# A two-layer diffusion step on 8 cores: small inputs as one table, loads and background casts in another order, and an expert's gate blocks ahead of its value blocks

**Trace summary.** How to read it: one execution, slowest core, us unless ns; L and a number is a source line. 1 busy time by engine, 2 the same in 40 slices (tenths; PEclk the granted TensorE clock), 3 DMA queues, 4 the chain that set the end, 5 groups by cost and what they waited for, 6 DMA issues and landing times.

```text
span 1885.9 us, 18186 instructions; the slowest of 8 cores (1852.1 to 1885.9 us)
## 1 busy us (share of the span) xinstructions
PE 1421.3 (75%) x6345; PEld 640.2 (34%) x6345; DVE 727.4 (39%) x874; ACT 626.9 (33%) x843; POOL 241.0 (13%) x261
## 2 busy tenths in 40 slices
PE   0477895489999997953429799997372999999890
PEld 0233332233444442431114244433131544444440
DVE  1552898335454553551114144443130112112126
ACT  1312887024101105750000465550180322222222
POOL 0003332200000001100000200000004111111103
PEclk9588997777789897987669899998695999999995
DMA  9669950995786768999994999936916167697507
GB/s 221 184 98 135 118 68 1 180 207 147 161 201 132 174 136 120 131 136 133 137 156 119 119 107 109 143 52 110 180 21 169 38 207 299 219 380 260 209 34 290
DMA packets 136009, 284.71 MB, mean 151 GB/s; under 512 B 21251, under 2 KB 76675, under 8 KB 133104
## 3 DMA queue, kind: packets, MB, share of 16 engines
q0 software_dynamic: 96240, 181.70, 55.8%
q1 hardware_dynamic: 39680, 101.84, 18.3%
HBM read 491.35 MB, written 79.72 MB: 303 GB/s over the span
## 4 chain that ended last, share of the span: by engine, by line
PE 61%; issue 10%; DMA 9%; DVE 7%; another core or an unknown queue 5%; ACT 4%; SPq 3%; POOL 1%; DVEq 0%; ACTq 0%; POOLq 0%
PE ps L507 17%; PE ps L940 10%; PE ps L952 4%; PE ps L598 4%; PE ps L529 4%; DMA wt<-exw_up,ix 4%; PE ps L746 4%; PE ps L642 2%; DMA ring<-l_w_out 2%; PE ps L825 2%; PE ps L827 2%; PE ps L838 2%; SPq L2048 2%; PE ps L840 2%
## 5 line engine op out<-in xcount | busy, mean ns | idle before, releaser
L507 PE MATMUL ps<-h,ring 128*128 128x512 bf16 (+1 forms) x1456 | 369.6, 414 | 34.5 <-DVE ymix L1477 18.5
L940 PE MATMUL ps<-wt,hT 128*128 128x512 bf16 (+1 forms) x1104 | 234.0, 365 | 10.8 <-DMA wt<-exw_up,ix 9.7
L507 PEld LDWEIGHTS ps<-h,ring 128*128 128x128 bf16 (+1 forms) x1456 | 150.2, 104 | 255.5 <-issue 144.3
L1804 DVE TENSOR_TENSOR aexp<-sgm,ps 128x512 bf16<-128x512 f32 (+1 forms) x69 | 44.3, 643 | 274.2 <-PE ps L940 271.3
L940 PEld LDWEIGHTS ps<-wt,hT 128*128 128x128 bf16 x1104 | 106.5, 98 | 117.4 <-issue 18.3
L529 PE MATMUL ps<-ymix,ring 128*128 128x512 bf16 x384 | 94.8, 414 | 51.9 <-DMA ring<-l_w_out 42.4
L1218 ACT ACTIVATE pT<-ps 128x1024 bf16<-128x1024 f32 x96 | 98.4, 1024 | 85.8 <-PE ps L827 85.8
L1311 DVE SCALAR_TENSOR_TENSOR wac<-wsb,siluc,wac 128x1024 f32<-128x1024 f32 x84 | 107.6, 1281 | 42.8 <-DMA wsb<-l_w_mod 37.8
L987 ACT ACTIVATE sq<-x 128x512 bf16<-128x512 f32 x64 | 35.5, 617 | 247.5 <-PE ps L495 97.6
L952 PE MATMUL ps<-wt,aT 128*128 128x512 bf16 x506 | 113.0, 379 | 0.8 <-ACT aT L1249 0.8
L1266 ACT ACTIVATE sgm<-ps 128x512 f32<-128x512 f32 (+1 forms) x69 | 38.8, 562 | 196.8 <-PE ps L940 196.7
(11 more groups left out here) (276 smaller groups left out, 1911.8 us busy)
## 6 DMA issues: line engine op xcount, KB each, us to landing
wsb<-l_w_mod SPq DMA_DIRECT2D x48, 1024.0 KB, 9.0
exw_gate<-l_exp_gate POOLq DMA_DIRECT2D x12, 1408.0 KB, 73.7
exw_up<-l_exp_up POOLq DMA_DIRECT2D x12, 1408.0 KB, 101.6
yrows<-ysb SPq DMA_DIRECT2D x23, 512.0 KB
ring<-l_w_in POOLq DMA_DIRECT2D x11, 1024.0 KB, 17.1
exw_down<-l_exp_down POOLq DMA_DIRECT2D x6, 1536.0 KB, 107.0
exw_down<-l_exp_down POOLq DMA_DIRECT2D x6, 1280.0 KB, 119.4
ring<-l_w_out POOLq DMA_DIRECT2D x8, 768.0 KB, 35.9
```

The costliest lines, as they stand in the source:

```text
L507: i = mm(out[0:M, :], v[:, kc, col:col + M], H(kc, hh), start=(kc == 0), stop=(kc == 7))
L940: i = mm(PS[v % 2 * 2 + k][:, 0:w], hT[s % 2][:, kc * 128:(kc + 1) * 128], ex(s, (EXG, EXU)[k] + (kc * 1408 + c0) * 2, w), start=(kc == 0) ...
L1804: tt_(out=at_[s % 2][:, c0:c0 + w], in0=sgm[w_ % 3][:, 0:w], in1=PS[w_ % 2 * 2 + 1][:, 0:w], op=ALU.mult).then_inc(*sig("am", (s, b)))
```

**Starting point.**

| | before |
|---|---|
| time, median of 3 (lowest, highest) | 1877.29 us (1876.77, 1880.37) |
| profiled execution | 1886.98 us, span of its slowest core 1885.9 us |
| spans of the 8 cores | 1852.1 to 1885.9 us |
| granted TensorE clock, mean of each core | 0.867 to 0.891 of full speed |
| PE, DVE, ACT, POOL busy on that core | 1421.3, 727.4, 626.9, 241.0 us |
| DMA queues of GpSimd and of SyncE | 181.70 MB at 55.8%, 101.84 MB at 18.3% of 16 engines' span |

**Reference program.**

```python
def even_mixer(h, h0, ...):            # layer 0
    u = h @ w_in                       # 1024 x 3584
    y_a = b_g * dwconv(c_g * x_a, conv_a, 1, 1)
    xc = dwconv(x_b, lru_conv_w, 2, 1) + lru_conv_b
    hf = rglru_dir(xc, wa[0], ba[0], wi[0], bi[0], lam[0], h0f, False)   # recurrence, both directions
    hb = rglru_dir(xc, wa[1], ba[1], wi[1], bi[1], lam[1], h0b, True)
    y = concat([y_a, (hf + hb) * gelu(gate)]) @ w_out                   # 1536 x 1024

def odd_mixer(h, ctx, ...):            # layer 1
    u = h @ w_in                       # latent q and kv, rope key, 3 x 512 for the long convolution
    y_c = attend(q, k, v)              # 8 heads, keys of 512 cached and 1024 own tokens
    y_d = x0 * long_conv(x1 * vv, hyena_filter(...), hy_bias)           # by matrices Fk, Fz and iF
    y = concat([y_c, y_d]) @ w_out

def moe_swiglu(h, w_router, b_router, e_gate, e_up, e_down):   # top 2 of 8 experts, width 1408
    ...
    act = silu(ht @ e_gate[e]) * (ht @ e_up[e]) * gates[..., None]
    out = act @ e_down[e]              # summed over the chosen experts

for layer in range(2):
    m = split(silu(c) @ w_mod + b_mod, 6)          # shifts, scales and gates of the layer
    x = x + m[2] * mixer(modulate(rmsnorm(x, n1), m[0], m[1]))
    x = x + m[5] * ffn(modulate(rmsnorm(x, n2), m[3], m[4]))   # dense SwiGLU 2816, then the experts
y = rmsnorm(x, final_norm)
```

**Change tried.**

1. Twenty-two small inputs (and the router's weights) are packed by the host into one table, which one transfer loads first; their own transfers fall away.
2. The modulation weights get seven buffers instead of three for their first seven loads, which are issued behind all of x.
3. The table `upper` is loaded at the start, and TensorE's router part no longer waits for the loads behind the second output projection, of which only `kcst` is left.
4. The four w_out loads of layer 0 are issued in and before the recurrence instead of behind it. Background casts: five before the recurrence as ever, then five in it (were none), four between the dense layer's loads (none), one behind the loads of layer 1's projections (seven), two in the latent stage's part (ten, which went behind it), and nineteen behind the ring loads of attention's weights (fourteen).
5. SyncE issues three pairs of the tables Fk and Fz before the long convolution (was one), the fourth pair and iF behind its start.
6. The row g5 (the last gate, spread over partitions) is prepared by GpSimd before attention's end and spread by TensorE within the router's norm; before, GpSimd and TensorE made it in turns ahead of the row scatter.
7. In a run of an expert TensorE does the three blocks of gates and then those of values, in four single PSUM banks; the gather of the next gate weights is issued after the last gate block, and not after the last value block.

```diff
 LRU recurrence, GpSimd:
+        out_weights(0, 0, 1)
         for j in range(8):
...
-        for q in range(4):
-            load(("wo0", q), wview(W["l0_w_out"], 0, 12, q * 256, 256), 12, 256)
+            if j in (2, 3, 6):
+                out_weights(0, *{2: (1, 2), 3: (2, 3), 6: (3, 4)}[j])
+            if 1 <= j < 6:
+                casts(4 + j, 5 + j)
 ffn(un, ...), GpSimd:
                 load(("fg", un, b), wview(wg, 0, 8, c0 + c, n), 8, n)
                 load(("fu", un, b), wview(wu, 0, 8, c0 + c, n), 8, n)
+                if b == 1:
+                    casts(10 + 2 * un, 11 + 2 * un)
             for q in range(4):
                 load(("fd", un, q), wview(wd, c0, 11, q * 256, 256), 11, 256)
+                if q == 0:
+                    casts(11 + 2 * un, 12 + 2 * un)
 Layer 1, GpSimd:
-        casts(5, 12)
+        casts(14, 15)
         fence(pool, "n2", ("act", "dve"))
         g.memset(kr_all[64:128, :], 0.0).then_inc(*sig("krz", 0))
-        fence(pool, "p1", ("pe", "act", "dve"))
-        casts(12, 17)
-        casts(17, 22)
+        casts(15, 17)
+        fence(pool, "p2", ("pe", "act", "dve"))
+        fence(pool, "p1", ("sp",))
+        for i in range(2):
+            g.memset(qr[i][:], 0.0).then_inc(*sig("qrz", i))
         load(("wqn",), wview(W["l1_wq_nope"], 0, 3, 0, 1024), 3, 1024)
         load(("wqr",), wview(W["l1_wq_rope"], 0, 3, 0, 1024), 3, 1024)
         load(("wkn",), wview(W["l1_wk_nope"], 0, 2, 0, 1024), 2, 1024)
         load(("wvv",), wview(W["l1_wv"], 0, 2, 0, 1024), 2, 1024)
-        casts(22, 36)
+        casts(17, 36)
         fence(pool, "p3", ("pe", "act", "dve"))
...
+        out_weights(1, 0, 4)
 Start and tables, SyncE:
-        d(out=cond[:], in_=cond_d).then_inc(*sig("cnd", 0, by=16))
-        d(out=flags[:], in_=pflag_d).then_inc(*sig("cnd", "all", by=16))
+        d(out=consts[:], in_=consts_d).then_inc(*sig("cst", 0, by=16))
         for c in range(8):
             d(out=x[:, c, :], in_=xv[:, c, :]).then_inc(*sig("xin%d" % c, 0, by=16))
-            if c in (1, 3, 5):
-                mod_weights(c // 2, c // 2 + 1)
...
-        for i, (t, src) in enumerate(consts):
-            d(out=t[:], in_=src).then_inc(*sig("cst", i, ("cst", "all"), by=16))
-        mod_weights(3, 12)
+        mod_weights(0, 7)
+        d(out=upper[:], in_=upper_d).then_inc(*sig("ecst", 1, by=16))
+        mod_weights(7, 12)
...
-        tables(0, 1)
+        tables(0, 3)
...
-        tables(1, 4)
+        fence(sp, "p2", ("pe", "act", "dve"))
...
+        tables(3, 4)
 Router, TensorE and GpSimd:
-        pe.wait_ge(*at("ecst", "all"))
+        pe.wait_ge(*at("ecst", 1))
         sumsq(3)
+        pe.wait_ge(*at("g5e", 0))
...
-        pe.wait_ge(*at("g5d", "one"))
-        pair_free(16)
-        for c in range(8):
-            pe.wait_ge(*at("g5d", c))
-            mm(P2[0][:, c * 128:(c + 1) * 128], ones_f[:], g5d[:], start=True, stop=True).then_inc(*sig("g5p", c))
 Runs of experts, TensorE:
-        def slot_gu(s, b):
+        def slot_gu(s, k, b):
             c0, w = FBLK[b]
-            v = 3 * s + b
-            if v >= 2:
-                pe.wait_ge(*at("am", divmod(v - 2, 3)))
-            for k in range(2):
+            u = 6 * s + 3 * k + b
+            if u >= 4:
+                s2, r = divmod(u - 4, 6)
+                pe.wait_ge(*(at("sgm", (s2, r)) if r < 3 else at("am", (s2, r - 3))))
...
-                slot_gu(s, 0)
+                slot_gu(s, 0, 0)
+                slot_gu(s, 0, 1)
             if s:
                 slot_a(s - 1)
             if s < NSLOT:
-                slot_gu(s, 1)
+                slot_gu(s, 0, 2)
+                slot_gu(s, 1, 0)
                 if s + 1 < NSLOT:
                     slot_h(s + 1)
-                slot_gu(s, 2)
+                slot_gu(s, 1, 1)
+                slot_gu(s, 1, 2)
 Runs of experts, GpSimd:
         for s in range(2, NSLOT + 1):
             if s < NSLOT:
+                pool.wait_ge(*at("gup", (s - 2, 2, 0)))
+                gather(s, EXG, "wg%d0" % (s % 2))
                 pool.wait_ge(*at("gup", (s - 2, 2, 1)))
-                gather(s, EXG, "wg%d0" % (s % 2))
                 gather(s, EXU, "wg%d1" % (s % 2))
```

More of the change, by code:

```diff
@@ L116 @@
 FBLK = ((0, 512), (512, 512), (1024, 384))
+CONSTS = {}
+NCONST = 0
+for _n, _w in (("cond", 8), ("flags", 4), ("bmod0", 48), ("bmod1", 48), ("norm1_0", 8), ("norm2_0", 8), ("norm1_1", 8), ("norm2_1", 8), ("conva", 12), ("lcw", 32), ("lcb", 8), ("ba", 16), ("bi", 16), ("lam", 16), ("h0", 16), ("hsw", 36), ("hsb", 12), ("hyb", 4), ("qn_g", 3), ("kvn_g", 2), ("rbias", 1), ("wr", 64)):
+    CONSTS[_n] = (NCONST, NCONST + _w)
+    NCONST += _w
 MODBANK = (2, 2, 7, 7, 7, 5, 5, 5, 5, 5, 5, 5)
@@ L248, in program @@
     ident_bf = m.put("ident_bf", [128, 128], BF16)
-    cond = m.put("cond", [128, 8])
+    consts = m.put("consts", [128, NCONST])
+    (cond, flags, bmod0, bmod1, n00, n10, n01, n11, conva, lcw, lcb, ba, bi, lam, h0, hsw, hsb, hyb, qn_g, kvn_g, rbias,
+     wr) = [consts[:, a:b] for a, b in CONSTS.values()]
+    bmod, nrm = [bmod0, bmod1], [[n00, n10], [n01, n11]]
+    rbias = rbias[0:8, :]
+    wr = wr.rearrange("p (c e) -> p c e", c=8)
+    upper = m.put("upper", [128, 128], BF16)
     siluc = m.put("siluc", [128, 8])
     one1 = m.put("one1", [128, 1])
-    flags = m.put("flags", [128, 4])
-    bmod = [m.put(f"bmod{L}", [128, 48]) for L in range(2)]
     mod = [m.put(f"mod{L}", [128, 48]) for L in range(2)]
-    nrm = [[m.put(f"n{k}_{L}", [128, 8]) for k in range(2)] for L in range(2)]
     gs = [[m.put(f"gs{k}_{L}", [128, 8]) for k in range(2)] for L in range(2)]
-    conva = m.put("conva", [128, 12])
     nconva = m.put("nconva", [128, 12])
-    lcw = m.put("lcw", [128, 32])
     nlcw = m.put("nlcw", [128, 32])
[L261 to L265, removed]
     hba = m.put("hba", [128, 16])
@@ L299, in program @@
     nb = norm_bufs()
+    nb_end = m.cur
     m.cur = base
@@ L337, in program @@
     wac = [m.put(f"wac{i}", [128, 1024]) for i in (1, 0)][::-1]
+    m.cur = wsb0 - 7 * 8192
+    assert m.cur >= nb_end
+    wsb += [m.put(f"wsb{i}", [128, 2, 1024]) for i in range(3, 7)]
     m.cur = base - 12 * 2048
@@ L376, in program @@
     spx = [[m.put(f"sp{i}_{q}", [128, 512]) for q in range(4)] for i in range(2)]
+    qr = [m.put(f"qr{i}", [128, T], BF16) for i in range(2)]
+    rcs = m.put("rcs", [128, T])
+    spx_end = m.cur - 8192
     m.cur = base1
-    rcs = m.put("rcs", [128, T])
-    qr = [m.put(f"qr{i}", [128, T], BF16) for i in range(2)]
     vt = [m.put(f"v{kt}", [128, 1024], BF16) for kt in range(NKT)]
@@ L395, in program @@
     g5row = m.put("g5row", [128, 1024])
+    m.cur = hoff
+    g5d = m.put("g5d", [128, 8, 128])
+    ones_f = m.put("ones_f", [128, 128])
     m.cur = hoff
@@ L496, in sumsq @@
                        stop=(c == 7)).then_inc(*sig("ss", (n, hh, c)))
+            if n == 3:
+                pe.wait_ge(*at("g5d", 7))
+                for c in range(8):
+                    mm(P2[2][:, c * 128:(c + 1) * 128], ones_f[:], g5d[:, c, :], start=True, stop=True).then_inc(
+                        *sig("g5p", c))
             for hh in range(2 if n == 3 else 0):
@@ L929, in ex @@
             return wt[:, o:o + n]
-        def slot_gu(s, b):
+        def slot_gu(s, k, b):
             c0, w = FBLK[b]
-            v = 3 * s + b
-            if v >= 2:
-                pe.wait_ge(*at("am", divmod(v - 2, 3)))
-            for k in range(2):
[L937 to L942, removed]
+            u = 6 * s + 3 * k + b
+            if u >= 4:
+                s2, r = divmod(u - 4, 6)
+                pe.wait_ge(*(at("sgm", (s2, r)) if r < 3 else at("am", (s2, r - 3))))
+            if b == 0:
+                pe.wait_ge(*(at("wg%d%d" % (s % 2, k), s) if s >= 2 else at("ex%s%d" % ("AB"[s], (EXG, EXU)[k]), 0)))
+            for kc in range(8):
+                i = mm(PS[u % 4][:, 0:w], hT[s % 2][:, kc * 128:(kc + 1) * 128],
+                       ex(s, (EXG, EXU)[k] + (kc * 1408 + c0) * 2, w), start=(kc == 0), stop=(kc == 7))
+            i.then_inc(*sig("gup", (s, b, k)))
         def slot_down(s):
@@ L995, in norm @@
             act.wait_ge(*at("gs", (L, k2)))
+            if n == 3:
+                act.wait_ge(*at("g5p", 7))
             for hh in range(2):
@@ L1265, in slot_gate @@
             act.wait_ge(*at("gup", (s, b, 0)))
-            av_(out=sgm[v % 3][:, 0:w], in_=PS[v % 2 * 2][:, 0:w], func=AF.Silu).then_inc(*sig("sgm", (s, b)))
+            av_(out=sgm[v % 3][:, 0:w], in_=PS[(6 * s + b) % 4][:, 0:w], func=AF.Silu).then_inc(*sig("sgm", (s, b)))
         slot_h(0)
@@ L1686, in dve_program @@
         norm(3)
+        dve.wait_ge(*at("g5p", 7))
+        cp(out=g5row[:], in_=P2[2]).then_inc(*sig("g5e", 0))
         dve.wait_ge(*at("ltr", 0))
@@ L1803, in slot_act @@
             dve.wait_ge(*at("gup", (s, b, 1)))
-            tt_(out=at_[s % 2][:, c0:c0 + w], in0=sgm[w_ % 3][:, 0:w], in1=PS[w_ % 2 * 2 + 1][:, 0:w],
```

(69 more changed lines are left out.)

88 lines of the change are left out of this document (24 added, 64 removed).

**Outcome.** The edit saved 8.1% of the run time.

| | before | after |
|---|---|---|
| median (lowest, highest) | 1878.83 us (1876.77, 1882.23) | 1742.62 us (1720.63, 1794.89) |
| ratio, undisturbed runs | | 0.9192, 95% interval 0.9121 to 0.9263 |

In two of the four runs of after one die had a lower clock, which lifts the median; the ratio leaves them out and puts the changed kernel at 0.9192 x 1878.83 = 1727 us. The forecast was 1722, with a range of 1690 to 1768.

The account below looks back on a forecast made before the run. Stretches bound by TensorE were taken to alternate with stretches where it waits for loads, which the change targets. Sum: 1877 - 98 - 40 - 6 - 8 - 42 + 20 + 6, plus about 12: near 1721 us; predicted 1722, between 1690 and 1768.

Parts of the forecast that it names:

- The convolution's waits would go, 98 us: Long convolution: fetching three table pairs before it and starting later casts behind it takes about 98 us off.
- Earlier issue of the tables: Before the long convolution: the first three table pairs fetched ahead, claimed with the later casts as about 98 us off together.
- Moving layer 0's w_out loads would give 40 us: First output projection: w_out loads moved into the recurrence remove TensorE's wait for weights of 42.4 us, 40 us off.
- Nineteen casts ahead of the second w_out loads would cost 20 us in attention: Attention: nineteen casts instead of fourteen ahead of the w_out loads make its projection wait about 20 us.
- 247 us of casts under 250 us of attention: Attention: nineteen casts of 13 us each take 247 us against 182, while attention lasts some 250 us to its projection.
- The router would give 42 us: Router: table upper loaded at the start, 27 us off; g5 out of GpSimd's way before the scatter, perhaps 15 more.
- a backlog would take 12 back: Behind attention: first experts' loads and the row scatter, queued behind the w_out loads, cost about 12 us.
- The new order in the runs of experts would give 8 us: Runs of experts: up weights are needed three gate blocks later, 8 us off.
- The start would give 6 us: Kernel start: DMA engines already full at 0.97, so one table instead of many brings order, not bandwidth: 6 us off.
- casts among the dense layer's loads cost 6: Dense layer: casts placed between its loads cost perhaps 6 us.

**Why the forecast of 1722 us was right, and where its terms were off.**

The kernel went from 1878.83 us to a ratio of 0.9192, about 1727 us. The main cause is that ten background casts of expert weights no longer share the DMA engines with the loads that the long convolution and the end of the latent stage wait for. Put back there alone, they made the changed kernel 59 us slower (ratio 0.9507) and the convolution 151 to 157 us long instead of 83. They now run under attention, where TensorE is busy at 96% while the DMA share is 1.01.

**The convolution's waits would go, 98 us.** Right in cause, low in size: the stage lost 115 us on core 1 (198 to 83). Idle time of TensorE made 100 of them, as forecast. The other 15 are its own work: the stage's matmuls kept it busy 97.3 us before and 82.0 after, at a granted clock of 0.73 before and 1.00 after. With the ten casts put back alone it was 92.5 us at 0.78. The sum had priced the waits and not the clock that falls with them; 2.4 GHz is the full clock, 1.2 the lower level. Earlier issue of the tables, which the forecast named in the same breath, is not needed for this gain: with their old order put back alone the kernel took 1731.46 us, ratio 0.919. What it is worth with the casts in the way stays open: the ten casts alone bring back 72 of the 115 us on average of cores 0 to 3, and the other 43 belong to the tables' late issue or to four more casts ahead of them, which no run separates.

The tables went over SyncE's queue and the casts over GpSimd's, and yet 1 MB of Fk took 83.3 us to land in the kernel before (median of four), against 6.8 us in the changed one. The Trainium skill, in *DMA: Bandwidth & Descriptors*, section *Queues, rings and completion order*, says that each DMA engine takes turns between the queue rows that have work, packet by packet. The traces agree: a queue of its own did not keep the table loads clear of the casts.

**Moving layer 0's w_out loads would give 40 us.** This step failed in size: the stretch from the recurrence's start to the projection's end shortened by 18 us on core 1 and by 12 on average of cores 0 to 3, and with the loads put back alone that stretch grew by 11 and the kernel was 20 us slower (ratio 0.9300). The forecast took the whole wait of 42.4 us as gain. But the projection also needs the recurrence's last output, and that was not there yet. In the kernel before, when it was written and when TensorE began:

```profile
335.50 1.23 DVE L1557 TENSOR_TENSOR ymix<-hd,gl 128x1024 bf16<-128x1024 f32 x1 [3.25 <-POOL hd L1917]
```

```profile
348.65 12.30 PE L529 MATMUL ps<-ymix,ring 128*128 128x512 bf16 x48 [33.11 <-DMA ring<-l_w_out]
```

The wait of 33.1 us began at 315.5 and the output was written at 336.7, so w_out alone held TensorE up for the last 12 us of it. The projection's first matmul is thus at 348.7 us, and not at 381, where the chain of waits first shows the stage. In the changed kernel:

```profile
329.12 23.85 PE L522 MATMUL ps<-ymix,ring 128*128 128x512 bf16 x97 [13.64 <-DVE ymix L1548]
354.56 7.93 PE L522 MATMUL ps<-ymix,ring 128*128 128x512 bf16 x36 [1.59 <-DVE x L1338]
369.35 3.54 PE L473 MATMUL ps<-one,wac 128*128 128x1 f32 x16 [6.86 <-DVE wac L1303]
```

For the 42.4 us of waits TensorE now has 16.8 for the recurrence's output (13.6 here and 3.2 earlier), 6.9 for the sums that VectorE makes of modulation weights, and 1.6 for a block of x: 17.1 us less, close to the 18 measured. I first took the modulation weights for a chain of waits, since SyncE waits for a small store before it issues them; issued ahead of that wait, their sums were ready 0.5 to 4.1 us sooner, w_out came 5 to 8 us late on three of four cores, and nothing was gained (ratio 0.9227). The DMA engines are full there, at 1.07 from 325 to 385 us.

**Nineteen casts ahead of the second w_out loads would cost 20 us in attention.** Right: the wait is 33.5 us, and attention with it grew by 20 on core 1 (252 to 272) and by 16 to 26 on cores 0 to 3. In the kernel before, TensorE stood 9.4 us at the same place for the last head's values, which the new wait covers, and 12.1 us instead of 8.6 for wv at attention's start. The forecast's 247 us of casts under 250 us of attention do not make the 20 by themselves; the rest is that the casts wait in the queue behind wv, which landed at 892 us, 8 us into attention, and that w_out then has to land behind them. With three of the casts taken out of the queue the wait vanished, and most of it came back as a wait for wv ahead of attention (8.6 to 26.7 us): the wait only changed its place.

**The router would give 42 us and a backlog would take 12 back.** The first half held: 43 us (124 to 81), of which 26.7 were the wait for the table upper and some 18.6 the scatter, which began 19.5 us behind its indices before and 0.9 us after. These figures are read from the traces; no run put the router's part back alone. The backlog was not there: the sorted rows landed 6.9 us after their issue, 6.8 before. This is a term that failed, at 12 us forecast and about nothing measured.

**The new order in the runs of experts would give 8 us.** About right: 4 us on core 1 (385 to 382), and 6 on average of cores 0 to 3. But it is not the waits for up weights alone. They did go (9.7 us before), while each of 22 runs now waits 0.27 us longer, 0.88 in place of 0.61, for ScalarE's copy of the transposed activations, because two gate blocks stand ahead of it in ScalarE's queue and not one; that is 6 us given back, and 3.4 us of waits for the sorted rows are new. On core 1 the stage's waits are the same in sum, 25.6 and 25.2 us, and its 4 us are less time for the same matmuls. With the old order put back alone the stage was 7 to 8 us longer on average of cores 1 to 3 and the kernel took 1725.68 us, ratio 0.9211, the same within the intervals.

**The start would give 6 us, and casts among the dense layer's loads cost 6.** The recurrence began 7 us earlier on core 1 and 2.5 to 7 on cores 0 to 3, but the same start code put it anywhere from 155 to 166 us in the six other kernels, so this gain is not clear of the spread. The casts cost TensorE one wait of 5.2 us for down weights, yet dense and latent stages together changed by -9, -9, +4 and +3 us on cores 0 to 3, so this term was nearly zero.

That the sum came within 5 us is in part luck. On core 1 it gives 156 us of gain, and 175 were measured: w_out gave 22 less than forecast and the runs of experts 4 less, while the convolution gave 17 more, the dense and latent stages 15, the router without its backlog 13 and the start 1; the kernel's end took 1 back. The time fell by less than core 1, 152 us, because it goes by the slowest core, which core 1 was before and is no longer.

**What to carry to other kernels.**

Background transfers cost least under stretches in which the compute engine has work and needs no load; move them there before you reorder the loads that suffer. Before you book a wait as gain, look for what else ends at the same place, and when: here 42 us of waits held 18 us of time on core 1 and 12 on average, because the producer of the other operand finished only 12 us before the wait ended. Where the DMA engines were at 1.0, three loads issued 8 us earlier were ready 0.5 to 4 us earlier and made another load late; what helped was fewer bytes ahead of the load.

**What the runs showed of the hardware that I had not expected.**

- A wait costs TensorE more than its length: the convolution's matmuls took 97.3 us of busy time when 100 us of waits interrupted them, 92.5 with 64 us of waits and 82.0 with none, at granted clocks of 0.73, 0.78 and 1.00. Over the whole of core 1 TensorE's busy time fell from 1421.3 to 1382.9 us with the same 6345 matmuls, 38 of the 175 us that the core became faster.
- The third of three 1 MB loads issued together into DMA engines at a share of 1.01 and more took 30.5 us to land; the first was in use 18.6 us after its issue.
- Sixteen indirect scatters leave GpSimd about 1.25 us apart, 20 us together, in both kernels, at a DMA share of 0.48 as at 0.63.
